# Two-block transformer in fp32: the first second-block layer's down projection as seven products of block sums

**Profiler page.** The page is one execution under the profiler, slowest core; times in us unless marked ns, Lnnn a source line. Parts: engine busy times, 40 slices in busy tenths (PEclk is TensorE's granted clock), DMA queues, the critical chain, the costliest instruction groups (busy, mean ns, idle before and its releaser), DMA issues.

```text
span 1880.0 us, 26596 instructions
## 1 busy us (share of the span) xinstructions
PE 1851.7 (98%) x8919; PEld 1493.9 (79%) x8919; DVE 1241.2 (66%) x2184; ACT 948.5 (50%) x1750; POOL 75.3 (4%) x110
## 2 busy tenths in 40 slices
PE   8999999999999999999999999999999999999998
PEld 7888888888888877677888888888757877888886
DVE  5887765733333376776666666336778568887878
ACT  5777664544433353565544444334466543433666
POOL 1111000000000000100200000000010020000000
PEclk9999999999999999999999999999999999999999
DMA  4222232333332224521333333333541136666564
GB/s 146 76 79 79 73 103 83 100 92 99 96 100 95 95 69 109 102 57 40 96 95 97 93 95 98 103 95 87 120 84 46 62 118 202 220 198 205 182 196 135
DMA packets 186671, 203.13 MB, mean 108 GB/s; under 512 B 50498, under 2 KB 125264, under 8 KB 186576
## 3 DMA queue, kind: packets, MB, share of 16 engines
q1 hardware_dynamic: 186472, 201.89, 36.1%
q10 hardware_dynamic: 104, 0.03, 0.0%
HBM read 179.44 MB, written 13.63 MB: 103 GB/s over the span
## 4 chain that ended last, share of the span: by engine, by line
PE 91%; DVE 5%; ACT 2%; issue 1%; DMA 1%; SPq 0%; DVEq 0%; ACTq 0%
PE bank_b L2861 16%; PE bank_b L2863 15%; PE bank_b L2862 15%; PE bank_a L2861 12%; PE bank_a L2862 11%; PE bank_a L2863 11%; PE bank_b L3357 2%; PE bank_b L3461 2%; PE bank_a L3442 1%; DVE w_lo L1772 1%; DVE arena L1772 1%; PE bank_a L2886 1%; DVE arena L1775 1%; PE bank_a L2889 1%; PE bank_a L2892 1%
## 5 line engine op out<-in xcount | busy, mean ns | idle before, releaser
L1772 DVE TENSOR_TENSOR w_lo<-w_raw,w_hi 128x512 fp32r<-128x512 f32 (+2 forms) x614 | 406.4, 675 | 441.9 <-ACT w_hi L1400 229.8
L1400 ACT ACTIVATE w_hi<-w_raw 128x512 fp32r<-128x512 f32 (+3 forms) x352 | 204.2, 594 | 338.6 <-PE bank_b L2863 163.6
L2861 PE MATMUL bank_b<-h_hi,w_hi 128*128 128x512 f32 (+1 forms) x952 | 372.9, 392 | 0.8 <-DVE w_lo L1772 0.4
L2863 PE MATMUL bank_b<-h_hi,w_lo 128*128 128x512 f32 (+1 forms) x952 | 369.2, 388 | 0.0
L2862 PE MATMUL bank_b<-h_lo,w_hi 128*128 128x512 f32 (+1 forms) x952 | 369.0, 388 | 0.0
L1037 ACT ACTIVATE w_hi<-w_raw 128x512 fp32r<-128x512 f32 x225 | 137.7, 627 | 227.9 <-PE bank_b L2863 116.9
L2861 PEld LDWEIGHTS bank_b<-h_hi,w_hi 128*128 128x128 f32 x952 | 178.8, 188 | 40.1 <-DVE w_lo L1772 2.2
L2862 PEld LDWEIGHTS bank_b<-h_lo,w_hi 128*128 128x128 f32 x952 | 178.8, 188 | 36.8 <-issue 1.4
L2863 PEld LDWEIGHTS bank_b<-h_hi,w_lo 128*128 128x128 f32 x952 | 178.7, 188 | 36.9
L2861 PE MATMUL bank_a<-h_hi,w_hi 128*128 128x512 f32 x513 | 201.7, 393 | 4.3 <-DVE var L1793 2.4
L2863 PE MATMUL bank_a<-h_hi,w_lo 128*128 128x512 f32 x513 | 200.3, 390 | 0.0
(11 more groups left out here) (381 smaller groups left out, 2791.0 us busy)
## 6 DMA issues: line engine op xcount, KB each, us to landing
w_raw<-in_w_up_dram SPq DMA_DIRECT2D x240, 256.0 KB, 3.1
w_raw<-in_w_down_dram SPq DMA_DIRECT2D x122, 256.0 KB, 2.6
arena<-arena SPq DMA_DIRECT2D x32, 268.0 KB, 4.0
w_raw<-in_w_in_dram SPq DMA_DIRECT2D x64, 128.0 KB, 2.3
w_raw<-in_w_gate_dram SPq DMA_DIRECT2D x32, 256.0 KB, 2.8
w_raw<-in_w_in_dram SPq DMA_DIRECT2D x32, 256.0 KB, 2.6
w_raw<-in_w_o_dram SPq DMA_DIRECT2D x32, 256.0 KB, 2.6
split_f<-in_w_down_dram SPq DMA_DIRECT2D x31, 256.0 KB, 4.5
```

The source lines that it names most:

```text
L1400: nc.scalar.activation(w_hi[:, s, 0:c], w_raw[:, s, 0:c], ACT.Copy).then_inc(w_round, 1)
L1772: return nc.vector.tensor_tensor(out_, a, b, op)
L2861: nc.tensor.matmul(out_, a_hi, b_hi, start=start, stop=False, skip_group_check=loose)
L2863: return nc.tensor.matmul(out_, a_lo, b_hi, start=False, stop=stop, skip_group_check=loose)
```

**Timings so far.**

- median of 3 runs: 1880.86 us (1880.34 to 1881.73)
- the profiled execution, its time: 1881.78 us
- its span in the trace: 1880.0 us
- TensorE (PE) matmuls busy: 1851.7 us, 98% of the span, 8919 instructions
- weight loads (PEld) busy: 1493.9 us, 79%
- VectorE (DVE) busy: 1241.2 us, 66%
- ScalarE (ACT) busy: 948.5 us, 50%
- chain that ended last: PE 91%, DVE 5%, ACT 2%, issue 1%, DMA 1%
- HBM read, written: 179.44 MB, 13.63 MB

**Computes.**

```python
def second_block(x, ...):
    for l in range(2):
        ...                                   # MLA attention and a convolution, projected and added to x
        h2 = _rmsnorm(x, g_ffn[l])
        z = _dwconv(h2 @ w_up[l], w_dw_ffn[l], b_dw_ffn[l])      # (512, 5632), 3 taps along the tokens
        zg, zv = jnp.split(z, 2, axis=-1)
        x = x + (jax.nn.silu(zg) * zv) @ w_down[l]               # (512, 2816) @ (2816, 1024)
    return _rmsnorm(x, g_final)
```

**Patch.** Layer 0's down projection takes the form of layer 1's: seven products of block sums for each of DP = 11 pairs of feature tiles. Each product is four output-feature tiles (weights stationary, 128x128) against 256 moving tokens (`product_turned`), so that the result stays with features on the partitions. The block sums of w_down[0] are made by VectorE within layer 0's up projection and stored to DRAM, and the sums of activations too. In both layers the weight sums begin one group later, and the four loads of each pair are spread over the group's weight loads instead of issued together. The loops over groups become straight code on SyncE, ScalarE and VectorE (TensorE's loop in the up projection stays), as does layer 0's down projection on all of them. The parts of the result are added to x by `update` during the second pass; only the front token half of each feature tile is added at the end. One ring buffer moves to `split[:, 8, :]`, and the first three weight chunks of layer 1 wait for another count of their ring.

```diff
-M_END = M_DOWN + 2 * F2T
+M_END = M_DOWN + 7 * (F2T // 2)
...
+DOWN_ORDER = (DOWN_BEGUN + [(kind, q) for kind in ("w21", "w22") for q in range(DP - 2, DP)],
+              DOWN_BEGUN + [(kind, q) for q in range(DP - 2, DP) for kind in ("w21", "w22")])
+FREED_LATE = {0: 7, 1: 7, 2: 7}
...
 for _q in range(DP):
-    _g, _late = 4 * _q // SUMS_EACH, _q < 3 or 4 * _q % SUMS_EACH >= 3
-    SUM_LOADS.setdefault((_g + 1, 2 if _q < 2 else 0) if _late else (_g, 6), []).append(_q)
-    SUM_STORES.setdefault(((4 * _q + 3) // SUMS_EACH + 2, 4), []).append(_q)
+    _g, _late = 1 + 4 * _q // SUMS_EACH, 4 * _q % SUMS_EACH >= 3
+    for _part in range(4):
+        SUM_LOADS.setdefault((_g + 1, 2 * _part) if _late else (_g, 2 * _part + 1), []).append((_q, _part))
+    SUM_STORES.setdefault((3 + (4 * _q + 3) // SUMS_EACH, 4), []).append(_q)
...
-                def load_sums(q):
-
-                    sp_.wait_ge(*sums_moved(q, 0))
-                    for two in range(2):
-                        for half in range(2):
-                            sp_.dma_start(sum_bufs[q % SUM_BUFS][2 * two + half],
-                                          down2_v[l, :, 2 * q + two, half, :]).then_inc(raw_moved[q % SUM_BUFS], 16)
+                def load_sums(q, part):
+                    sp_.wait_ge(*sums_moved(l, q, 0))
+                    sp_.dma_start(sum_bufs[q % SUM_BUFS][part],
+                                  down2_v[l, :, 2 * q + part // 2, part % 2, :]).then_inc(raw_moved[q % SUM_BUFS], 16)
...
-                    sums = iter(SUM_ORDER[SUMS_EACH * g:SUMS_EACH * g + SUMS_EACH] if l + 1 == DEPTH2 else [])
+                    sums = iter(SUM_ORDER[SUMS_EACH * (g - 1):SUMS_EACH * g] if g else [])
...
-                    if l + 1 == DEPTH2:
-                        act_sums(g)
+                    act_sums(g)
                     split(3)
-                    if l + 1 == DEPTH2:
-                        last_act_sum(g)
+                    last_act_sum(g)
...
+                        elif l + 1 < DEPTH2:
+                            high, low, u2 = slice(4 + 2 * t, 6 + 2 * t), slice(2 * t, 2 * t + 2), ("u2", t)
+                            if q == 3:
+                                update("xz", t, u2, x_t[:, high, FRONT], in_tiles(sum_u[:, t, :]), bank_copied, 6)
+                            elif q == 4:
+                                update("xv", t, u2, x_t[:, low, BACK], in_tiles(sum_u[:, t, :]), bank_copied, 6)
+                            elif q == 5:
+                                update("u3", t, u2, sum_p7[:, t, :], sum_u[:, t, :], bank_copied, 6)
+                            elif q == 6:
+                                update("c22", t, ("u3", t), sum_p7[:, t, :], sum_p5[:, t, :], bank_copied, 6)
+                            elif q == 7:
+                                update("xc", t, ("c22", t), x_t[:, high, BACK], in_tiles(sum_p7[:, t, :]), bank_copied, 6)
...
                 if l > 0:
-                    dve.wait_ge(w_used, m0 - 2)
+                    for t in range(2):
+                        update("v", t, ("xv", t), x_t[:, 2 * t:2 * t + 2, BACK], in_tiles(acc_v[:, t, :]), w_used, down_first(0) + DOWN_AT[0][("t4", DP - 1)] + 1)
                     for f in range(KT + 1):
...
-                            x_add(f, sets[f // 4])
...
+                            tt(x_t[:, f, FRONT], x_t[:, f, FRONT], by_feature(acc_x if f < 4 else acc_z)[:, f % 4, :], ALU.add).then_inc(x_new, 1)
...
+            def product_turned(kind, q, acc, tiles, start):
+                n, u, first = factor_of(0, kind, q)
+                c = slice(first, first + HS)
+                for f in tiles:
+                    r = slice(f * P, f * P + P)
+                    last = mm3(by_feature(acc)[:, f, :], ring_hi(0, n)[:, r], ring_lo(0, n)[:, r], as_hi[:, u % 4, c], as_lo[:, u % 4, c],
+                               start and f % 2 == 0, False, True)
+                return last
...
+            def down_features(emptied):
+                pe.wait_ge(z_out, emptied)
+                for n, (kind, q) in enumerate(DOWN_ORDER[0][0:4 * DP]):
+                    if n == 4:
+                        pe.wait_ge(z_out, emptied + 4)
+                    product_turned(kind, q, accs[kind], range(4), q == 0).then_inc(w_used, 1)
+                for kind, q in DOWN_ORDER[0][4 * DP:-4]:
+                    if q == 0:
+                        pe.wait_ge(bank_copied, {"w21": 2, "t4": 4, "w22": 6}[kind])
+                    product_turned(kind, q, accs[kind], range(4), False).then_inc(w_used, 1)
+                for kind in ("w21", "w22"):
+                    for two in range(2):
+                        for q in range(DP - 2, DP):
+                            last = product_turned(kind, q, accs[kind], (2 * two, 2 * two + 1), False)
+                            if two:
+                                last.then_inc(w_used, 1)
+                        if not two:
+                            last.then_inc(yt_made, 1)
...
                 if l + 1 < DEPTH2:
-                    down_all(m0 + M_DOWN, F2T // 2, was["as_ready"], z_out, was["z_out"] + 4 * (F2G - 1))
+                    down_features(was["z_out"] + 4 * (F2G - 1))
                 else:
                     down_tokens(was["z_out"] + 4 * (F2G - 1))
```

More of the change, by code:

```diff
@@ L133 @@
 PASS1, PASS2 = ("w11", "t3", "t2", "t1"), ("w21", "t4", "w22")
-DOWN_ORDER = ([(kind, q) for kinds in (PASS1[:2], PASS1[2:]) for q in range(2) for kind in kinds]
+DOWN_BEGUN = ([(kind, q) for kinds in (PASS1[:2], PASS1[2:]) for q in range(2) for kind in kinds]
               + [(kind, q) for q in range(2, DP) for kind in PASS1]
@@ L262, in pieces2 @@
 def pieces2(n):
+    if n >= M_DOWN and (n - M_DOWN) % RING < SLOTS:
+        return 0
     if M_KV <= n < M_Q:
@@ L474, in two_blocks, with by_feature, down_first, ring_hi @@
         acc_x, acc_v, acc_z, acc_y = bank_a[:, 0:2, :], bank_a[:, 2:4, :], bank_b[:, 0:2, :], bank_b[:, 2:4, :]
[L475 to L493, removed]
+        accs = {"w11": acc_x, "t3": acc_v, "t2": acc_y, "t1": acc_z, "w21": acc_x, "t4": acc_v, "w22": acc_z}
+        def by_feature(acc):
+            return acc.rearrange("p a (b n) -> p (a b) n", b=2)
+        def down_first(l):
+            return first_chunk(l) + M_DOWN
+        def ring_hi(l, n):
+            return first_hi[n % RING] if n % RING < SLOTS else w_hi[:, (down_first(l) + n) % SLOTS, :]
+        def ring_lo(l, n):
+            return first_lo_[n % RING] if n % RING < SLOTS else w_lo[:, (down_first(l) + n) % SLOTS, :]
+        def raw_of(l, n):
+            return first_raw[n % RING] if n % RING < SLOTS else w_raw[:, (down_first(l) + n) % SLOTS, :]
+        def moved_before(l, r):
+            return 16 + l * (128 * len(range(r, DP, SUM_BUFS)) + 16 * len(range(r, 7 * DP, RING)))
+        def sums_moved(l, q, times):
+            r = q % SUM_BUFS
+            return raw_moved[r], moved_before(l, r) + 128 * (q // SUM_BUFS) + 64 * times
+        def raw_landed(l, n):
             r = n % RING
             if r < SLOTS:
-                return raw_moved[r], 16 + 128 * len(range(r, DP, SUM_BUFS)) + 16 * (n // RING + 1)
+                return raw_moved[r], moved_before(l, r) + 128 * len(range(r, DP, SUM_BUFS)) + 16 * (n // RING + 1)
             last = M_DOWN - SLOTS + (n - SLOTS) % SLOTS
-            return w_land[(d0 + n) % SLOTS], landed2(DEPTH2 - 1, last) + 16 * (n // RING + 1)
+            return w_land[(down_first(l) + n) % SLOTS], landed2(l, last) + 16 * (n // RING + 1)
         def unit(u):
@@ L886, in _ @@
[L886 to L900, removed]
+                        sp_.dma_start(factor_sums[l, q, KINDS.index(kind)], sum_bufs[q % SUM_BUFS][n]).then_inc(raw_moved[q % SUM_BUFS], 16)
@@ new lines, in _ @@
+                for g in range(1, F2G):
+                    for k in range(KT):
+                        n = M_UP + g * KT + k
+                        load2(n, [(slot_of(n).rearrange("p (v c) -> p v c", v=2), up2_v[l, :, k, :, g, :])])
+                        for q in SUM_STORES.get((g, k), ()):
+                            store_sums(q)
+                        for q, part in SUM_LOADS.get((g, k), ()):
+                            load_sums(q, part)
+                store_sums(DP - 1)
+                d0 = down_first(l)
@@ new lines, in _ @@
+                sp_.wait_ge(w_split, d0 - 2 * SLOTS)
+                for q in range(DP - SUM_BUFS, DP):
+                    sp_.wait_ge(*sums_moved(l, q, 2))
+                for n, (kind, q) in enumerate(DOWN_ORDER[l]):
+                    if n >= SLOTS:
+                        sp_.wait_ge(w_split, d0 + n - RING + 1)
+                    if kind in KINDS:
+                        src = factor_sums[l, q, KINDS.index(kind)]
+                    else:
+                        src = down2_v[l, :, 2 * q + (kind != "w11"), int(kind == "w22"), :]
+                    sp_.dma_start(raw_of(l, n), src).then_inc(raw_landed(l, n)[0], 16)
+                    if l + 1 == DEPTH2 and n == 4 * DP:
```

(246 more changed lines are left out.)

201 lines of the change are left out of this document (40 added, 161 removed).

**Outcome.** The edit saved 0.73% of the run time.

The kernel after takes 1867.49 us (median of 4 runs, 1866.63 to 1868.39), the kernel before, beside it, 1881.26 us: 13.8 us less, ratio 0.9927 with a 95% interval of 0.9914 to 0.9940.

The account below looks back on a forecast made before the run. The prediction took TensorE's matmuls in layer 0's down projection as the bound: 1880.9 us, less 9.0 us for the shorter stretch, plus 0.6 us for new waits, gave 1872.5 us, 8 times in 10 within 1869.8 to 1876.8 us.

Parts of the forecast that it names:

- TensorE sets the end in the down projection: Layer 0's down projection: only the number and pace of TensorE's matmuls can shorten this stretch, 119.6 us before the change.
- the count of products: Layer 0's down projection: the number of products alone would give an eighth less, 15 us; the forecast took 9.0 us.
- a short chain elsewhere in the kernel: 30 matmuls of 256 columns starting from 317.18 to 320.65 us: 29 steps of 0.1197 us, taken as the new pace.
- 0.6 us for new waits: Allowance for TensorE waits between layer 0's down-projection passes and at the handover to layer 1: 0.6 us added.
- The strongest counter-case: Layer 0's down projection: VectorE falls behind 0.2 us in each of 77 products, 15 us, ending at 1887 us.
- TensorE stays full in both: Layer 1's up and down projections: TensorE stays full with VectorE at 14.4 and 15.0 of 15 us.
- the waits for weight rests, 1.9 us: Layer 1: all TensorE's waits for weight rests come to 1.9 us, read as VectorE keeping up.

**Why the time fell further than forecast.**

The main cause of the outcome: two gains add. With the new schedule of the weight sums undone in layer 1 and the rest of the change left in, the kernel took 1873.07 us where the kernel before took 1881.87 us, 8.8 us less, and the traces before and after place this in layer 0's down projection (109.8 us for 119.7 us). With the new schedule alone put into the kernel before, it took 1876.32 us, 5.6 us less. The forecast had the first and left out the second.

What was right: TensorE sets the end in the down projection, and the count of products does not give the gain by itself. The forecast took 924 matmuls of 256 columns at 0.1197 us from a short chain elsewhere in the kernel, 110.6 us for 119.6 us, 9.0 us less, and 0.6 us for new waits. Measured were 0.1188 us and 109.8 us. Only one new wait appeared in the stretch, 0.2 us at the start of the down projection; that handover took 0.58 us from start to start in place of 0.23 us. The start of the down projection as a whole came 1.1 us later. Besides the handover, the last matmul of layer 0's up projection already started 0.8 us later (1161.43 for 1160.65 us), and the statistics matmuls ahead of that projection's second group 0.3 us later (942.7 for 942.4 us); no wait is listed between these two in either kernel, and what slowed TensorE there is open. So 9.9 us in the stretch and 8.8 us in the time stand against a forecast of 8.4 us. That these come so close is partly luck: the stretch lost 0.9 us more than forecast, and the loss outside it was 1.1 us, at other places than the 0.6 us that was allowed for waits between the passes and at the handover to layer 1.

The Trainium skill, "TensorE: Matmul & The Clock Gate", section "Back-to-back issue gap", gives 262 cycles for a lone matmul of 256 columns; at 2.4 GHz, 924 of them would be an estimated 100.9 us. The trace does not agree: 109.8 us, with new weights loaded for each matmul. The measured step is the one to use.

What was right of VectorE: although it was busy for 15.0 of 15 us in parts of the new down projection, TensorE lost next to nothing to it there (14.91 and 15.00 us busy in two such windows). The strongest counter-case, 0.2 us lost on each of 77 products, did not occur.

The step that failed: "TensorE stays full in both" of layer 1's stages, its up and its down projection, so that the sum has no term for layer 1. It was read from windows in the middle of the up and down projections, and the waits for weight rests, 1.9 us, were set aside as small. The diff, however, moves the weight sums and their loads in layer 1 too, and the list of TensorE's waits before, from which the 1.9 us were taken, also has a wait of 2.4 us for the variance, near the start of layer 1's up projection, which the forecast did not name. That wait had a price beyond its own length: for a window of 3.4 us behind it the granted clock was 0.50 (1.2 GHz). In 22 us TensorE ran 70 matmuls where it runs 96 after the change; 26 x 0.2266 us = 5.9 us, of which the idle times of 2.4, 0.9 and 0.8 us are 4.1 us. Had the forecast asked what the moved loads and sums cost where they had stood, and priced it by these windows, the sum would have been 1881.3 - 8.4 - 5.9 = 1867.0 us.

How the burst of loads in the old schedule did it: eight loads of 256 KB took 4.16 us to issue from one queue; the weight load behind them left that much later and was usable only 6.3 us after its issue (the median of the weight loads there is 3.4 us), ScalarE waited 5.31 us for it, VectorE 5.25 us for ScalarE, and the variance stood behind that weight rest in VectorE's program. With only this burst put back into the kernel after, the kernel took 1870.87 us, and the 2.4 us gap and the half clock were back. With only the sums put back to the first group, their loads spread, it took 1869.76 us, with one gap of 2.0 us, because VectorE came late to the next weight rest.

The Trainium skill, "TensorE: Matmul & The Clock Gate", section "Architectural detail: the array is 16× 32×32, not 1× 128×128", says that VectorE takes its instructions strictly in order. The trace agrees: the variance starts at 1540.41 us, directly after the weight rest that had held VectorE since 1534.56 us (1539.81 less 5.25 us), though the statistics matmuls that it reads had ended 3.7 us earlier (the last starts at 1536.1 us and takes 0.59 us).

**What to carry to other kernels.**

Price every part of a diff at every place where it acts: a part that looks like upkeep for the main one (loads spread, sums moved) can gain more than half as much by itself (5.6 us here beside 8.8 us). When the bounding engine is 98% busy, list its few waits by place and ask of each which instruction in front of the releaser was itself late; bulk loads in a queue in front of a needed load, and elementwise work in front of an instruction that frees a bank, both show only there. A halved width is priced from a chain of that width in the trace, not from the share of work that it saves.

**What the runs showed of the hardware.**

A chain of 256-column matmuls, each with new 128x128 weights, ran at 0.1188 us a step while each weight load was recorded as 188 to 192 ns long and the loads were busy 15.00 of 15 us: consecutive loads overlap in the records, and a full bar of weight loads did not mean that they held the chain at their own length.

Each idle time of 2.0 to 2.5 us on TensorE at the start of layer 1's up projection (2.39, 2.49, 2.42 and 2.01 us, in four kernels) was followed by a stretch of some 3 us at the lower clock (a granted clock of 0.50 in windows of 3.0 to 3.4 us in each of them). The shorter ones of 0.84 to 0.95 us, two in each of the two kernels with the old schedule, were not. Lengths between these were not seen in that place. The clock had been full before each of them, with TensorE running matmuls one after the other.
